# Layer C of a two-block model: one head group two quarters sooner, and its diagonal by GpSimd products and ones weights

### What is the reference?

```python
def hgrn2_chunkwise(q, k, v, log_f):
    L = C_CHUNK
    q = q * DK ** -0.5
    ...
    def step(carry, inp):
        diff = G_[..., :, None, :] - G_[..., None, :, :]
        pair_decay = jnp.exp(jnp.where(incl, diff, -jnp.inf))
        attn = jnp.einsum("bhld,bhlsd,bhsd->bhls", q_, pair_decay, k_)
        o = einsum(qd_, state) + einsum(attn, v_)
...
def hgrn2_mixer(u, w_in, lower_bound, norm_gain, w_out):
    q, f, i, gate = split(u @ w_in)
    k = (1.0 - lb) * jax.nn.sigmoid(-f)
    o = hgrn2_chunkwise(silu(q), k, i, log_f)
    y = head_rms_norm(o, norm_gain) * jax.nn.silu(gate)
    return y @ w_out
```

### What does the change do?

Group 0's levels go behind quarters 14 to 21 (group 1's stay), with the evictions, the scalings and the output of group 0 two quarters sooner too; VectorE leaves out the low part of a piece in its turn s = 14 and makes two in s = 15. The scaling of k for group 1 on ScalarE goes from turn 11 to 13. The diagonal is made in another way: GpSimd multiplies k and q element by element (128x1024 per group) ahead of its decay products for group 1, TensorE sums the products over the channels with 128x32 ones as weights (4 matmuls of 256 columns per group, behind quarters 16 and 17), and VectorE copies the diagonal's entries with a predicate into a tile that GpSimd had set to zero. The first left scaling of a group waits for GpSimd's product.

```diff
     def group_near(g):
         return near_att[:, 8 * g:8 * g + 8, :]
 
+    kq = [view(scr, 4096 + g * GB, 8, P) for g in range(2)]
+    DIAG_KEPT = (2, 0)
+
+    def diag_psum(g):
+        return psum[:, c_bank(g, 1), 0:8 * NEAR]
+
+    def pool_c_near0():
+        pool.wait_ge(act, "square", "n10", 0)
+        pool.q.memset(near_att.rearrange("p j n -> p (j n)"), 0.0).then_inc(pool.done, pool.mark("C.near0"))
+
+    def pool_c_kq(g):
+        pool.wait_ge(act, "C.silu", g)
+        pool.wait_ge(act, "C.ks", g)
+        hs = heads_of(g)
+        pool.q.tensor_tensor(kq[g].rearrange("p j n -> p (j n)"), ck[:, hs, :].rearrange("p h s -> p (h s)"),
+                             cq[:, hs, :].rearrange("p h s -> p (h s)"), ALU.mult).then_inc(
+            pool.done, pool.mark("C.kq", g))
+
     def pe_c_diag(g):
-        pe.wait_ge(act, "C.silu", g)
-        pe.wait_ge(act, "C.ks", g)
-        for j in range(8):
-            h = 4 * g + j // 2
-            for lo in range(0, P, NEAR):
-                at = (j % 2) * P + lo
-                last = mm(psum[lo:lo + NEAR, c_bank(1, g), NEAR * j:NEAR * (j + 1)], ck[:, h, at:at + NEAR],
-                          cq[:, h, at:at + NEAR], loose=True)
+        pe.wait_ge(pool, "C.kq", g)
+        for lo in range(0, P, NEAR):
+            last = mm(diag_psum(g)[lo:lo + NEAR].rearrange("p (j n) -> p j n", n=NEAR), c_("ones", 0, NEAR),
+                      kq[g][:, :, lo:lo + NEAR], loose=True)
         last.then_inc(pe.done, pe.mark("C.diag", g))
 
     def dve_c_diag(g):
         dve.wait_ge(pe, "C.diag", g)
-        dve.q.tensor_tensor(group_near(g), psum[:, c_bank(1, g), 0:8 * NEAR].rearrange("p (j n) -> p j n", n=NEAR),
-                            c_("near_ident").unsqueeze(1).broadcast_to([P, 8, NEAR]), ALU.mult).then_inc(
+        dve.wait_ge(pool, "C.near0")
+        if DIAG_KEPT[g]:
+            dve.wait_ge(dve, "C.kept", DIAG_KEPT[g] - 1, g)
+        dve.q.copy_predicated(group_near(g), c_("near_ident").bitcast(I32).unsqueeze(1).broadcast_to([P, 8, NEAR]),
+                              diag_psum(g).rearrange("p (j n) -> p j n", n=NEAR)).then_inc(
             dve.done, dve.mark("C.diag", g))
 
     def pe_c_level(i, g):
         n, b = LEVELS[i], c_bank(i, g)
         if i == 0:
+            pe.wait_ge(act, "C.ks", g)
             pe.wait_ge(dve, "C.qd", g)
+            if g == 1:
+                pe.wait_ge(dve, "C.diag", 0)
         else:
             pe.wait_ge(dve, "C.right", i, g)
             pe.wait_ge(dve, "C.left", i, g)
-        if i == 1:
-            pe.wait_ge(dve, "C.diag", g)
+        if i == 1 and g == 1:
+            pe.wait_ge(dve, "C.diag", 1)
         elif i >= 2:
             pe.wait_ge(act if i - 2 >= FAR else dve, "C.kept", i - 2, g)
         for j in range(8):
@@ -3586,6 +3606,8 @@
         n = LEVELS[i - 1]
         if i > 1:
             dve.wait_ge(dve, "C.left", i - 1, g)
+        else:
+            dve.wait_ge(pool, "C.kq", g)
         dst = c_pair(kd_f, n, g, 0)
         dve.q.tensor_tensor(dst, dst, c_whole(n, g, 1), ALU.mult).then_inc(dve.done, dve.mark("C.left", i, g))
 
@@ -3593,10 +3615,12 @@
 
         n = LEVELS[i]
         dve.wait_ge(pe, "C.level", i, g)
-        if i > 0:
+        if i == DIAG_KEPT[g]:
+            dve.wait_ge(dve, "C.diag", g)
+        elif i > 0:
             dve.wait_ge(dve, "C.kept", i - 1, g)
         else:
-            dve.wait_ge(dve, "C.diag", g)
+            dve.wait_ge(pool, "C.near0")
         dst = group_near(g).rearrange("p j (b two n) -> p j b two n", two=2, n=n)[:, :, :, 1, :]
         mask = c_("near", 16 * i, 16 * (i + 1)).rearrange("p (b n) -> p b n", n=n)
         src = psum[:, c_bank(i, g), 0:128].rearrange("p (j b n) -> p j b n", j=8, n=n)
@@ -3690,16 +3714,15 @@
         pe_c_first()
         for s in range(4, 32):
             pe_c_quarter(s)
-            if s == 16:
+            if s == 14:
                 pe.wait_ge(dve, "ev", "C", 1)
-                pe_c_diag(0)
-            if 16 <= s <= 23:
-                pe_c_step(s - 16, 0)
-            if s == 17:
-                pe_c_diag(1)
+            if 14 <= s <= 21:
+                pe_c_step(s - 14, 0)
+            if s in (16, 17):
+                pe_c_diag(s - 16)
             if 18 <= s <= 25:
                 pe_c_step(s - 18, 1)
-            if s == 25:
+            if s == 23:
                 pe_c_out(0)
             if s == 27:
                 pe_c_out(1)
@@ -3728,25 +3751,25 @@
                 act_c_ex(s // 4 - 1)
                 act_c_ln(s // 4 - 1)
                 act_c_gates_end(s // 4 - 1)
-            elif s in (7, 11):
-                act_c_k_scaled(s // 4 - 1)
+            elif s in (7, 13):
+                act_c_k_scaled(s // 12)
             elif s == 10:
                 act.q.preload_act_table_set("silu_and_others")
             elif s == 16:
                 act.q.preload_act_table_set("natural_log_exp_and_others")
-            if s in (22, 24):
+            if s in (20, 24):
                 g = s // 24
                 act_c_near(g)
                 act_c_kept(FAR, g)
-            if s in (23, 25):
+            if s in (21, 25):
                 act_c_kept(LAST, s // 25)
-            elif s in (24, 26):
+            elif s in (22, 26):
                 act_c_att1(s // 26)
             if s in (20, 24):
                 act_token_half("C", s // 4 - 1, c_dst(s // 4 - 1), s // 4 % 2 ^ 1, "n10")
-            if s == 26:
+            if s == 24:
                 act_c_square(0)
-            elif s == 27:
+            elif s == 25:
                 act_c_rstd(0)
                 act.q.preload_act_table_set("silu_and_others")
             elif s == 28:
@@ -3779,11 +3802,9 @@
         for s in range(4, 32):
             if s in (12, 16):
                 dve_c_q_ev(s // 4 - 3)
-            if s in (17, 18):
-                dve_c_diag(s // 18)
-            if 17 <= s <= 23:
-                dve_c_right(s - 16, 0)
-                dve_c_left(s - 16, 0)
+            if 15 <= s <= 21:
+                dve_c_right(s - 14, 0)
+                dve_c_left(s - 14, 0)
             if s == 16:
                 dve_c_q(1)
             if 19 <= s <= 25:
@@ -3792,7 +3813,8 @@
             if s == 29:
                 dve_c_gated(0)
                 dve_c_sums(1)
-            dve_split(C_AT + 3 + s + (s in (9, 10)))
+            if s != 14:
+                dve_split(C_AT + 3 + s + (s in (9, 10)))
             if s == 12:
                 dve_c_q(0)
             if s in (4, 8):
@@ -3801,15 +3823,17 @@
                 dve_c_k(s // 4 - 1)
             elif s in (6, 10):
                 dve_c_gate(s // 4 - 1)
-            if 17 <= s <= 21:
-                dve_c_kept(s - 17, 0)
+            if s in (17, 18):
+                dve_c_diag(s - 17)
+            if 15 <= s <= 19:
+                dve_c_kept(s - 15, 0)
             if 19 <= s <= 23:
                 dve_c_kept(s - 19, 1)
             if s in (20, 24):
                 dve_token_half("C", s // 4 - 1, c_dst(s // 4 - 1), s // 4 % 2 ^ 1, "n10")
-            if s == 26:
+            if s == 24:
                 dve_c_sums(0)
-            elif s == 28:
+            elif s == 26:
                 dve_c_heads(0)
             elif s == 30:
                 dve_c_heads(1)
@@ -3829,8 +3853,11 @@
         pool_post_gain(1, 1, (dve, "gain", "f0", 1, 1))
         pool.wait_ge(dve, "n10", "lo", 0)
         pool.q.memset(att, 0.0).then_inc(pool.done, pool.mark("C.att0"))
+        pool_c_near0()
+        pool_c_whole(0)
         for g in range(2):
-            pool_c_whole(g)
+            pool_c_kq(g)
+        pool_c_whole(1)
```

### What does the profiler show before the change?

One profiled execution on the slowest core, in us unless ns is written; L12 is line 12 of the kernel. 1 busy time (PEld: TensorE's weight loads), 2 busy tenths in 40 slices (PEclk: granted clock), 3 DMA queues, 4 the chain that ended last, 5 costly groups with the idle time before them and its releaser, 6 DMA issues.

```text
span 939.9 us, 17165 instructions
## 1 busy us (share of the span) xinstructions
PE 931.4 (99%) x6974; PEld 813.7 (87%) x6974; DVE 757.7 (81%) x1215; ACT 623.8 (66%) x1045; POOL 17.4 (2%) x28
## 2 busy tenths in 40 slices
PE   9999999999999999999999999999999999999997
PEld 7878889988889987889888888899888898888886
DVE  5787678555867998787999888877886789988885
ACT  6666776447767756578766666678457787666664
POOL 0000000000000000000000000003100000000000
PEclk9999999999999999999999999999999999999999
DMA  8734454743253433264576556645534546765551
GB/s 315 237 118 145 146 174 144 227 141 123 86 184 117 159 112 132 90 177 161 178 228 221 187 191 183 202 135 164 175 120 151 202 128 208 220 212 183 192 199 48
DMA packets 44654, 157.80 MB, mean 168 GB/s; under 512 B 4896, under 2 KB 6432, under 8 KB 44576
## 3 DMA queue, kind: packets, MB, share of 16 engines
q1 hardware_dynamic: 43568, 154.02, 51.0%
q0 software_dynamic: 576, 2.10, 0.6%
q10 hardware_dynamic: 432, 0.59, 0.2%
HBM read 155.65 MB, written 1.05 MB: 167 GB/s over the span
## 4 chain that ended last, share of the span: by engine, by line
PE 96%; DVE 2%; ACT 1%; DMA 1%; issue 0%; SPq 0%; DVEq 0%; ACTq 0%
PE psum L429 94%; PE psum L438 3%; DMA x_res<-in_x 1%; DVE scr L2298 0%; DVE feat L2004 0%; DVE w_lo L407 0%; ACT w_hi L394 0%; DVE x_res L2945 0%; DVE normed L1144 0%; ACT L1262 0%; DVE feat L2028 0%; SPq L837 0%; ACT u_hi L644 0%; DVE u_lo L655 0%; ACT normed L2917 0%
## 5 line engine op out<-in xcount | busy, mean ns | idle before, releaser
L407 DVE TENSOR_TENSOR w_lo<-raw,w_hi 128x1024 fp32r<-128x1024 f32 x241 | 291.0, 1221 | 42.0 <-ACT w_hi L394 41.6
L394 ACT ACTIVATE w_hi<-raw 128x1024 fp32r<-128x1024 f32 x241 | 249.5, 1052 | 48.8 <-PE psum L429 39.0
L429 PE MATMUL psum<-w_hi,u_hi 128*128 128x512 f32 x336 | 135.2, 403 | 0.3 <-DVE u_lo L655 0.2
L429 PE MATMUL psum<-w_hi,u_lo 128*128 128x512 f32 x336 | 130.9, 390 | 0.0
L429 PE MATMUL psum<-u_both,w_hi 128*128 128x512 f32 (+1 forms) x544 | 124.4, 377 | 0.0
L429 PEld LDWEIGHTS psum<-u_both,w_hi 128*128 128x128 f32 x544 | 97.9, 188 | 18.4
L429 PE MATMUL psum<-w_lo,u_hi 128*128 128x512 f32 x336 | 103.8, 390 | 0.0
L429 PE MATMUL psum<-u_hi,w_hi 128*128 128x256 f32 x320 | 81.6, 287 | 0.0
L429 PE MATMUL psum<-u_lo,w_hi 128*128 128x256 f32 x320 | 80.0, 283 | 0.0
L429 PEld LDWEIGHTS psum<-w_hi,u_hi 128*128 128x128 f32 x336 | 63.0, 188 | 14.4 <-issue 2.2
L429 PEld LDWEIGHTS psum<-w_lo,u_hi 128*128 128x128 f32 x336 | 63.0, 188 | 13.9 <-DVE w_lo L407 0.3
(11 more groups left out here) (335 smaller groups left out, 1593.1 us busy)
## 6 DMA issues: line engine op xcount, KB each, us to landing
raw<-in_pieces SPq DMA_DIRECT2D x287, 512.0 KB, 3.7
post_gain<-in_norm_gains POOLq DMA_DIRECT2D x4, 512.0 KB, 4.0
x_res<-in_x SPq DMA_DIRECT2D x4, 256.0 KB, 5.6
const<-in_table SPq DMA_DIRECT2D x1, 672.0 KB, 5.3
out_x<-x_res SPq DMA_DIRECT2D x1, 512.0 KB, 2.6
cols<-in_cols SPq DMA_DIRECT2D x1, 384.0 KB, 4.4
raw<-in_pieces ACTq DMA_DIRECT2D x1, 256.0 KB, 4.2
raw<-in_pieces SPq DMA_DIRECT2D x1, 256.0 KB, 3.8
```

What stands on the lines that cost most here:

```text
L394: act.q.activation(w_hi[slot[i]][:, :], raw[i % RAW][:, :], ACT.Copy).then_inc(act.done, act.mark("hi", i))
L407: dve.q.tensor_tensor(w_lo[slot[i]][:, :], raw[i % RAW][:, :], w_hi[slot[i]][:, :].bitcast(F32), ALU.subtract).then_inc(dve.done, dve.mark ...
L429: return pe.q.matmul(o, lhs, rhs, start=start, stop=stop, **kw)
```

### How long did it take before?

| | before |
|---|---|
| median of 3 runs | 941.44 us (940.08 to 941.69) |
| the profiled execution | 941.2 us, span 939.9 us |
| TensorE (PE) busy | 931.4 us, 99% |
| weight loads (PEld) busy | 813.7 us, 87% |
| VectorE (DVE) busy | 757.7 us, 81% |
| ScalarE (ACT) busy | 623.8 us, 66% |
| GpSimd (POOL) busy | 17.4 us, 2% |
| chain that ended last | PE 96%, DVE 2%, ACT 1%, DMA 1% |

### Faster or slower?

Run time stayed within half a per cent, up by 0.39%.

The changed kernel is slower: 945.51 us in the median of 7 runs (943.67 to 947.07) against 941.44 us (940.08 to 942.16). The ratio is 1.0039, with a 95% interval of 1.0029 to 1.0048.

A forecast was written before the change was run, and what follows sets the result against it. The prediction took TensorE to bound the kernel throughout. Its terms, -1.2 for stops removed, +0.4 for interruptions and +0.2 for VectorE, summed to -0.6 us, giving 940.8 us, range 939.3 to 942.6.

The forecast's parts named there:

- the cost of VectorE's lateness: Behind quarters 16 and 17: group 0's second scalings meet group 1's q eviction, may hold TensorE; 0.2 us in the sum.
- The strongest counter-case: Quarters 15 to 19 each wait some 0.5 us for late VectorE, three stops stay; near 943.6 us, chance of slower 0.12.
- the stops in the bursts: Three TensorE halts within bursts where both groups' steps share a quarter, 1.47 us together; most expected to go, 1.2 us.
- The diagonal by ones: Behind quarters 16 and 17, sums by ones replace the diagonal's pairs on TensorE; claimed to save next to nothing.
- The price of a further interruption: Two more layer C quarters are interrupted by steps, estimated at 0.2 us each, 0.4 us together.
- the spreading: Layer C steps spread so only quarters 18 to 21 carry both groups; claimed to pay by removing stops, 1.2 us.
- instruction supply: Supposed cause of TensorE's three stops within bursts of short pairs, from their constant distance in instructions; 1.47 us together.

### Why was the prediction wrong?

**The main cause.** GpSimd's two element-wise products of k and q, 128x1024 each, make VectorE stand still, and TensorE, which bounds the kernel, waits for VectorE. With them the changed kernel took 945.51 us (before: 941.44); with these two instructions left out and all operations of TensorE and VectorE kept, it took 940.65 us (before, on that chip: 941.75). Put into the kernel before, unused, they raised it from 941.75 to 946.16 us. While one runs, VectorE's next subtraction (the low part of a weight piece, L407) takes 3.4 us instead of 1.22, and ends 1.1 us after GpSimd's product.

**The step that failed** was the cost of VectorE's lateness: it "may hold TensorE behind quarters 16 and 17 for a few tenths of a us". The sum put 0.2 us on it. It counted VectorE's own work there, the eviction of q of 1.28 us beside group 0's scalings, and GpSimd's products stood in it at nothing, without a reason. VectorE was 4.4 us late instead: the scaling of k by the decay that TensorE's step behind quarter 17 waits for ended at 673.48, and at 669.06 without the products. TensorE idled 2.83 us for it, beside 0.23 and 0.44 us at two earlier places, 3.5 us in all. The two low parts lost 2.2 us each. About 1.0 us more went where GpSimd's decay products for group 1, put off by the second product, met two scalings (1.29 and 1.09 us instead of 0.68); no run has the products without that delay, so the shares are read from the trace alone.

**Not in the sum at all** was the clock. After the idle 2.83 us TensorE was granted 0.50 of its clock for 3.4 us. With that wait filled by idle products on TensorE, the clock stayed at 1.00 and the time fell to 944.11 us, so about 1.4 us of the loss is the clock's. The spread goes with it: of the seven runs of the changed kernel, the two with a mean clock of 1.000 took 943.67 and 944.30 us, the two with 0.995 took 947.07 and 946.78 us, and the eight runs with the wait filled lie within 943.76 to 944.33. In the kernel before with the products added the mean clock does not order the four runs (945.71 us at 0.997, 945.99 and 946.33 at 1.000), so there the waits brought the loss in two runs without the slow clock.

**The strongest counter-case was the right one, with too small a chance and price.** It said that GpSimd's products and the doubled low parts make VectorE late, at 943.6 us; the chance of slower was given as 0.12. The products did it, not the doubled low parts: without the products these stayed and cost nothing that can be measured. Two parts of the counter-case were wrong: that the stops in the bursts remain, and that each of quarters 15 to 19 waits some 0.5 us, where one wait of 2.83 us carried most of it.

**The warning stood in the profile of before.** These two rows are from its timeline at 640 us: a low part of VectorE and a decay product of GpSimd.

```profile
640.34 1.22 DVE L407 TENSOR_TENSOR w_lo<-raw,w_hi 128x1024 fp32r<-128x1024 f32 x1
...
640.50 1.95 POOL L3492 TENSOR_TENSOR big<-scr 128x512 f32<-128x512 f32 x1 [20.05 <-DVE scr L3460]
```

And this is the same GpSimd operation for the other group, beside an eviction from PSUM.

```profile
653.48 1.28 DVE L599 SCALAR_TENSOR_TENSOR feat<-psum,rms_buf 128x512 f32<-128x512 f32 x2
...
653.63 1.04 POOL L3492 TENSOR_TENSOR big<-scr 128x512 f32<-128x512 f32 x1 [8.02 <-DVE scr L3460]
```

One shape, 1.95 us and 1.04 us: the first stood until VectorE's low part ended at 641.56 and ran the 0.89 us after it; the second ran beside an operation with one input in PSUM, and neither was slowed. From that pair one reads that the engines exclude each other when VectorE reads two operands from SBUF, and one estimates that a product of twice the length (about 2 x 1.04 us) can hold VectorE for some 2.1 us if it gets in first. It lengthened the low part by 2.2 us.

**What held.** The diagonal by ones saves next to nothing on TensorE: from the first sum to the next load it took 0.58 us (667.19 to 667.77), and the old diagonal took 0.62. The stops of 0.48, 0.41 and 0.58 us in the bursts of two groups went away, as forecast. The price of a further interruption was near: a step of 64 pairs alone lengthened a quarter from 2.72 to 3.62 us, so 0.90 us (quarter 16 with group 0 sooner and the old diagonal), two such steps together quarter 18 of before from 2.72 to 4.17 us, 1.45; apart they cost 2 x 0.90 - 1.45 = 0.35 us more (0.2 was estimated).

**Not shown: that the spreading pays.** With the two products left out the kernel came to -1.1 us (941.75 to 940.65, interval -0.2% to 0), near the -0.6 us of the sum. But with group 0 just as early and the diagonal as before it came to 941.53 us, -0.2 us (interval -0.11% to +0.08%), and two stops, 0.37 and 0.58 us, remained. So what gain there is came only where the new diagonal's 112 fewer load and matmul pairs were there too; the interval of the first run just touches no change, and that of the second spans it.

**Open.** That the stops in the bursts are a matter of instruction supply was inferred from their constant distance, and from their going when the bursts got thinner; with the steps spread and the old diagonal two of them stayed, and no run isolated the cause.

### What carries over to other kernels?

Moving work to an idle GpSimd is not free for a busy VectorE: before the move, look in the trace for a pair of their operations that overlap, and see which of the two is longer than elsewhere. A long GpSimd instruction beside VectorE operations with two SBUF inputs is to be priced as VectorE time, and by whether VectorE's next operation is on the way to the engine that bounds the kernel. A wait of a few us on a full TensorE is to be priced with the slow clock behind it, here half as much again (1.4 us after 2.83). It does not come in every run: 3.4 us at 0.50 bring the mean clock of a 944 us run down to 0.998, and two of the seven runs of the changed kernel had 1.000.

### What was not expected of the hardware?

- A 128x1024 VectorE subtraction of 1.22 us took 3.42 to 3.44 us beside a GpSimd product of that size, in the changed kernel and in the one before with the products added; each time GpSimd's own product in turn stood until the VectorE operation started 40 to 50 ns earlier was done.
- One idle stretch of 2.83 us of TensorE, in a kernel whose TensorE is 99% busy, was followed by 3.4 us at a granted clock of 0.50; a like one of 2.62 us in the kernel before with the products added by 0.52. In that same run an idle stretch of 1.51 us was followed by 1.00. With the 2.83 us filled with idle products the clock kept 1.00.
